# Mixer attention in another order: probabilities of heads 0 to 3 normalised earlier, two output tiles begun ahead of the last heads

### What does this kernel compute?

```python
def blocked_causal_attention(logits_fn, v):
    for q0, q1 in zip(edges[:-1], edges[1:]):        # 272 queries in blocks
        s = logits_fn(q0, q1).astype(jnp.float32)
        s = jnp.where(causal, s, -jnp.inf)
        p = jax.nn.softmax(s, axis=-1).astype(v.dtype)
        outs.append(jnp.einsum('bhqk,bkhd->bqhd', p, v[:, :q1]))

def ssd_mixer(z, xbc, dt_raw, conv_w, conv_b, dt_bias, a_log, d_skip, norm_g):
...
    y = y + d_skip.astype(f32)[:, None] * xs
    y = y.reshape(b, L, SSD_D) * jax.nn.silu(z.astype(f32))
    y = rms_norm(y.reshape(b, L, SSD_GROUPS, SSD_D // SSD_GROUPS), 1.0).reshape(b, L, SSD_D) * norm_g

def fox_mixer(q, k, v, f_raw, f_b):                  # heads 0 to 3
...
        s = jnp.einsum('bqhd,bkhd->bhqk', q[:, q0:q1], k[:, :q1]).astype(jnp.float32) * scale
        return s + (c[:, :, q0:q1, None] - c[:, :, None, :q1])

def mla_mixer(cq, ckv, k_rope, q_norm_g, w_uq, kv_norm_g, w_ukv, cos, sin):   # heads 4 to 7
...
```

### What does the change do?

Only the order of work and some banks are changed; every product and sum is the same.

- VectorE runs `finish(0)` and `finish(1)` ahead of `ssd_out(l, 2)` and `ssd_out(l, 3)`, then `finish(2)` and `finish(3)`; `masked(4)` and `masked(5)` follow, then the two reads of the state-space sums. The four last scalings stand ahead of `finish(6)` and `finish(7)`.
- TensorE multiplies the state-space sums after `turned` of heads 2 and 3 (not after heads 0 and 1), in banks 7 and 6. The results of the pairs go to banks 6, 7, 0, 1.
- After the third pair TensorE makes k = 0 to 5 of the output tiles 0 and 1, 12 matmuls, in banks 6 and 7; the other four follow the last pair, and the projection goes on with tile 2.
- ScalarE's list is put in the matching order.

```diff
@@ TensorE, out_projection
-            def out_projection(name, layer, k_tiles, rhs, T, n0=0, in_pairs=None):
+            def out_projection(name, layer, k_tiles, rhs, T, first=0, in_pairs=None):
...
-                for n in range(DT):
+                for n in range(first, DT):
@@ new constants
+        ATTENDED_BANKS = (6, 7, 0, 1)
+        SSD_SUM_BANKS = (7, 6)
+        EARLY_K = 6
@@ TensorE, attended: -b = 6 + p % 2, +b = ATTENDED_BANKS[p] (ScalarE the same)
@@ TensorE, mixer
+                To = after_mixer(l)
+                mixed = lambda k: tl(US, k, To, xview(To))
+                out_rest = []
                 for p in range(4):
                     for e in range(2):
                         turned(2 * p + e)
+                    if p == 1:
+                        eng.wait_ge(a2p, pe.nth(a2p))
+                        for g, b in enumerate(SSD_SUM_BANKS):
+                            eng.wait_ge(*freed(b))
+                            for k in range(2):
+                                m = mm(bank[b][:, 0:T], cm("ones"), tl(2, 2 * g + k, T), k == 0, k == 1, hold=k)
+                                if k:
+                                    m.then_inc(closing(b, "vector"), 1)
+                    if p < 3:
+                        eng.wait_ge(logits_masked, pe.nth(logits_masked, 6))
                     if p < 2:
-                        eng.wait_ge(logits_masked, pe.nth(logits_masked, 6))
                         logits(p + 2)
-                    if p == 0:
-                        eng.wait_ge(a2p, pe.nth(a2p))
-                        for g in range(2):
-                            eng.wait_ge(*freed(6 + g))
-                            for k in range(2):
-                                m = mm(bank[6 + g][:, 0:T], cm("ones"), tl(2, 2 * g + k, T), k == 0, k == 1, hold=k)
-                                if k:
-                                    m.then_inc(closing(6 + g, "vector"), 1)
                     attended(p)
-                eng.wait_ge(logits_masked, pe.nth(logits_masked, 6))
-                for b in (6, 7):
+                    if p == 2:
+                        eng.wait_ge(v2p, pe.nth(v2p))
+                        for n in range(2):
+                            eng.wait_ge(*freed(6 + n))
+                        for n in range(2):
+                            for k in range(EARLY_K):
+                                mm(bank[6 + n][:, 0:To], w(("mix_out", l, n, k)), mixed(k), k == 0, False)
+                            out_rest.append([w(("mix_out", l, n, k)) for k in range(EARLY_K, 8)])
+                for b in ATTENDED_BANKS[2:]:
                     eng.wait_ge(*freed(b))
-                eng.wait_ge(v2p, pe.nth(v2p))
-                To = after_mixer(l)
-                out_projection("mix_out", l, 8, lambda k: tl(US, k, To, xview(To)), To)
+                for n in range(2):
+                    for k in range(EARLY_K, 8):
+                        m = mm(bank[6 + n][:, 0:To], out_rest[n][k - EARLY_K], mixed(k), False, k == 7, hold=k == 7)
+                        if k == 7:
+                            m.then_inc(full["vector"][6 + n], 1)
+                out_projection("mix_out", l, 8, mixed, To, first=2)
@@ ScalarE, mixer
                 decays(3)
                 exps(2)
                 exps(3)
+                turned(0)
+                turned(1)
                 eng.wait_ge(v2a, a.nth(v2a))
                 act(arena[:, 2, 0:4, 0:T], arena[:, US, 0:4, 0:T], ACT.Square).then_inc(a.sig(a2p), 1)
-                turned(0)
-                turned(1)
+                exps(4)
+                attended(0)
+                exps(5)
                 turned(2)
-                exps(4)
                 turned(3)
-                exps(5)
-                attended(0)
-                turned(4)
-                exps(6)
-                turned(5)
-                exps(7)
                 eng.wait_ge(v2a, a.nth(v2a))
                 inverse_root(small[:, 0:2, 0:T], small[:, 0:2, 0:T], a2v)
+                exps(6)
                 attended(1)
+                exps(7)
+                turned(4)
+                turned(5)
+                attended(2)
                 turned(6)
                 turned(7)
-                attended(2)
                 attended(3)
 
             for l in range(DEPTH):
@@ VectorE, mixer
                 masked(2)
                 weighted(3)
                 masked(3)
+                finish(0)
+                finish(1)
                 ssd_out(l, 2)
                 ssd_out(l, 3)
-                finish(0)
-                finish(1)
-                for g in range(2):
-                    eng.wait_ge(full_for_vector[6 + g], v.nth(full_for_vector[6 + g]))
-                    nv.tensor_scalar(small[:, g, 0:T], bank[6 + g][:, 0:T], 1.0 / 256, EPS_LN, ALU.mult, ALU.add).then_inc(v.sig(free["vector"][6 + g]), 1)
+                finish(2)
+                finish(3)
+                masked(4)
+                masked(5)
+                for g, b in enumerate(SSD_SUM_BANKS):
+                    eng.wait_ge(full_for_vector[b], v.nth(full_for_vector[b]))
+                    nv.tensor_scalar(small[:, g, 0:T], bank[b][:, 0:T], 1.0 / 256, EPS_LN, ALU.mult, ALU.add).then_inc(v.sig(free["vector"][b]), 1)
                 nv.memset(cols[:, 59:60], 0.0).then_inc(v.sig(v2a), 1)
-                for h in range(2, 6):
-                    finish(h)
-                    masked(h + 2)
-                finish(6)
-                finish(7)
+                finish(4)
+                finish(5)
+                masked(6)
+                masked(7)
                 eng.wait_ge(a2v, v.nth(a2v))
                 for j in range(4):
                     nv.scalar_tensor_tensor(out=tl(US, j, T), in0=tl(US, j, T), scalar=pc(f"ssd_g{l}", j),
                                                  in1=small[:, j // 2, 0:T], op0=ALU.mult, op1=ALU.mult).then_inc(v.sig(v2p if j == 3 else vstep), 1)
+                finish(6)
+                finish(7)
 
             def ssd_out(l, j):
 
```

More of the change, by code:

```diff
@@ L1413, in attended @@
                 def attended(p):
-                    b = 6 + p % 2
+                    b = ATTENDED_BANKS[p]
                     vt = FV if p < 2 else MV
```

### What did one profiled run look like?

One profiled execution on the slowest core, in us unless ns is written; L12 is line 12 of the kernel. 1 busy time (PEld: TensorE's weight loads), 2 busy tenths in 40 slices (PEclk: granted clock), 3 DMA queues, 4 the chain that ended last, 5 costly groups with the idle time before them and its releaser, 6 DMA issues.

```text
span 2225.5 us, 40451 instructions
## 1 busy us (share of the span) xinstructions
PE 2076.9 (93%) x17526; PEld 1884.5 (85%) x17526; DVE 1186.7 (53%) x2199; ACT 899.0 (40%) x1307; POOL 710.3 (32%) x316
## 2 busy tenths in 40 slices
PE   3998998999889999999999898999999998989998
PEld 3786776889888888899999795899989997858897
DVE  6345555763673447635551755645165419437652
ACT  0443123553546335544333543333343334434543
POOL 0260002315573004146116540321651175203124
PEclk9999998999999999999999997999999999979999
DMA  8474442455343014554554340344445443314552
GB/s 329 193 299 185 154 147 102 172 190 188 133 152 133 2 58 160 187 187 154 179 176 171 115 151 1 134 176 179 174 143 179 172 171 114 114 38 151 188 187 80
DMA packets 49680, 340.48 MB, mean 153 GB/s; under 512 B 6368, under 2 KB 8416, under 8 KB 8672
## 3 DMA queue, kind: packets, MB, share of 16 engines
q1 hardware_dynamic: 49504, 337.90, 42.0%
HBM read 336.83 MB, written 1.05 MB: 152 GB/s over the span
## 4 chain that ended last, share of the span: by engine, by line
PE 79%; DVE 10%; ACT 4%; POOL 3%; issue 2%; DMA 2%; SPq 0%; ACTq 0%; POOLq 0%; DVEq 0%
PE bank L542 78%; DMA ada_ring<-ada 2%; POOL acc L2705 2%; POOL ring_low L2661 1%; DVE arena L1997 1%; DVE arena L2025 1%; PE bank L548 1%; ACT high L1512 1%; DVE arena_parts L2020 1%; DVE arena L1984 1%; DVE arena L2012 1%; DVE ZZ L2238 0%; DVE XX L2247 0%; DVE arena L2226 0%; DVE acc L2090 0%
## 5 line engine op out<-in xcount | busy, mean ns | idle before, releaser
L542 PE MATMUL bank<-arena_parts,high 128*128 128x272 f32 (+2 forms) x4512 | 1027.1, 315 | 51.1 <-ACT arena_parts L1537 27.7
L542 PEld LDWEIGHTS bank<-arena_parts,high 128*128 128x128 f32 x4512 | 748.9, 191 | 102.3 <-issue 37.7
L542 PE MATMUL bank<-arena_parts,ring_low 128*128 128x272 f32 (+2 forms) x2736 | 780.7, 288 | 0.0
L1512 ACT ACTIVATE high<-ring 128x2048 fp32r<-128x2048 f32 x237 | 453.1, 1914 | 623.2 <-PE bank L542 593.3
L2661 POOL TENSOR_TENSOR ring_low<-ring,high 128x2048 fp32r<-128x2048 f32 x105 | 485.1, 4624 | 605.6 <-ACT high L1512 605.6
L542 PEld LDWEIGHTS bank<-arena_parts,ring_low 128*128 128x128 f32 (+1 forms) x2736 | 522.6, 191 | 1.1
L2033 DVE TENSOR_TENSOR ring_low<-ring,high 128x2048 fp32r<-128x2048 f32 x132 | 304.1, 2304 | 180.1 <-ACT high L1512 180.1
L542 PE MATMUL bank<-hidden_high,high 128*128 128x256 f32 (+1 forms) x1056 | 303.2, 287 | 0.0
L542 PE MATMUL bank<-hidden_low,high 128*128 128x256 f32 (+1 forms) x1056 | 301.1, 285 | 0.0
L542 PE MATMUL bank<-hidden_high,ring_low 128*128 128x256 f32 (+1 forms) x1056 | 300.2, 284 | 0.0
L2661 POOL TENSOR_TENSOR hidden_low<-arena,hidden_high 128x256 fp32r<-128x256 f32 (+1 forms) x132 | 111.7, 849 | 574.9 <-DVE hidden_high L2049 574.9
(11 more groups left out here) (329 smaller groups left out, 2218.8 us busy)
## 6 DMA issues: line engine op xcount, KB each, us to landing
ring<-stream SPq DMA_DIRECT2D x269, 1024.0 KB, 4.8
ada_ring<-ada SPq DMA_DIRECT2D x48, 1024.0 KB, 5.8
con<-consts SPq DMA_DIRECT2D x1, 1542.5 KB, 10.9
con<-consts SPq DMA_DIRECT2D x1, 1040.0 KB, 6.8
arena<-xin SPq DMA_DIRECT2D x1, 1024.0 KB, 11.8
out<-arena SPq DMA_DIRECT2D x2, 512.0 KB, 2.9
prob_even<-consts SPq DMA_DIRECT2D x1, 384.0 KB, 11.5
par<-params SPq DMA_DIRECT2D x1, 272.5 KB, 9.5
```

Of the source, the lines that this page charges most:

```text
L542: ins = nc.tensor.matmul(o, l, r, start=start, stop=stop_, skip_group_check=True)
L1512: act(high[:, q % HIGHS], ring[:, s % RING], ACT.Copy).then_inc(a.sig(high_ready), 1)
```

### How long did it take before?

| what | value |
|---|---|
| median of 3 runs | 2227.22 us (2223.52 to 2236.03) |
| span of the profiled execution | 2225.5 us |
| TensorE matmuls busy | 2076.9 us (93%) |
| TensorE weight loads busy | 1884.5 us (85%) |
| VectorE busy | 1186.7 us (53%) |
| ScalarE busy | 899.0 us (40%) |
| GpSimd busy | 710.3 us (32%) |
| chain of work that ended last | PE 79%, DVE 10%, ACT 4%, POOL 3%, issue 2%, DMA 2% |

### What was expected?

TensorE in attention was taken as bound by VectorE and ScalarE handing over head pairs, then by its clock. Per mixer 1.8 + 1.05 + 5.0 + 0.5 = 8.3 us, less 0.8: 7.5, twice 15; 2227 - 15 is 2212 us, range 2203 to 2222.

### What happened to the run time?

Faster: a run takes 1.2% less time than it did.

| | before | changed |
|---|---|---|
| median | 2227.85 us (2223.52 to 2236.03, 4 runs) | 2198.0 us (2197.68 to 2206.99, 4 runs) |
| ratio | | 0.9878, 95% interval 0.9863 to 0.9893 |
| span of the profiled execution | 2225.5 us | 2196.1 us |
| mean granted clock of TensorE | 0.967 | 0.979 |

What follows compares the result with a forecast made beforehand.

Steps and rivals of the forecast that it cites:

- The first wait: Ahead of head 0 in each mixer: moving four VectorE operations from in front of it removes 1.8 us of 2.47 us.
- The waits for heads 2 and 3: Second head pair of each mixer: both heads are ready ahead of use, which removes the 1.05 us wait for head 3.
- The clock behind these waits: Two low-clock stretches of TensorE per mixer: 6.7 us come back if the clock stays up; three quarters, 5.0 us, counted.
- The clock behind the third wait: Third head pair: the 1.76 us wait stays, somewhat longer, and the clock falls as before; nothing counted for the clock.
- new waits: At the banks and the two late output tiles: about 0.8 us lost per mixer.
- The early output tiles: 12 early matmuls cover the wait for heads 6 and 7: 0.5 us per mixer against the longer third-pair wait.

### Why the prediction had the sign and the cause right and the size too small

The prediction was 2212 us, with a range from 2203 to 2222; the changed kernel took 2198.0 us, below the range, and 2203.1 us when timed again. It counted 15 us, and 27 us came in the first timing and 24 us in the second, which lies just inside the range.

**The main cause, as measured.** The change makes TensorE's waits in the two mixers shorter, and behind most of the shorter waits the granted clock stays at 2.4 GHz where it had fallen to 1.2 GHz. From the last state-space weighting of a mixer to the first matmul of the feed-forward part behind it, the two mixers together took 151.7 us before and 126.1 us after, 25.6 us less: for 18.0 us of this TensorE executes the same matmuls in less time (busy 130.7 us before, 112.7 us after, mean granted clock 0.84 and 0.83 before, 0.96 and 1.00 after), and 7.6 us are less waiting. That the clock, and not earlier data, gives the larger part of the 18.0 us was shown by adding useless work: six matmuls of constants were put into two waits of each mixer of the old kernel, with the order on the other engines unchanged and the awaited heads ready no sooner. It fell from 2227.5 to 2215.8 us (ratio 0.9952, 0.9936 to 0.9968), its mixers became 12.3 us shorter, and four blocks of logits of about 7.0 us took 4.41 us each. The rest of the 18.0 us, behind the third wait of each mixer, is read from the profiles only.

**The first wait: right.** The prediction said that taking four VectorE operations from in front of head 0 would shorten its wait of 2.47 us by 1.8 us; it became 0.70 us. With that one move alone the old kernel took 2217.8 us against 2227.5 us, and with that one move undone the new one took 2210.5 us against 2198.0 and 2203.1 us. The move is worth 7 to 13 us, of which the two waits are 3.5 us.

**The waits for heads 2 and 3: slightly low.** The prediction counted the wait of 1.05 us ahead of head 3 as removed, and it was; the 0.40 us ahead of head 2 went as well.

**The clock behind these waits: the right mechanism, sized too low.** In each mixer two stretches at 1.2 GHz were to give back 6.7 us if the clock stayed up, and the prediction counted three quarters of it, 5.0 us. From the last state-space weighting to the end of the second pair's product a mixer took 28.4 us before and 19.0 us after, 9.4 us less. The removed waits are 3.2 us of it (1.77, 0.40 and 1.05), so the clock gave 6.2 us. The same part of the second profile of the changed kernel gave 1.6 us less in one of its two mixers, where the clock fell once more behind the 0.70 us wait. The discount of a quarter had no row behind it, and cost 1.2 us in each mixer.

**The clock behind the third wait: the step that failed.** The prediction said that the wait for the third pair of heads stays, somewhat longer, that the clock falls there as before, and that this part brings 0.5 us less 0.8 us for new waits. It brought 2.6 us in the first mixer and 4.2 us in the second, from the end of the second pair's product to the first matmul of the feed-forward part (48.45 to 45.86 us, and 46.49 to 42.31 us); a second profile of the changed kernel gives the same. Of this the waits are 0.6 us in each mixer, for the wait became shorter, 1.76 to 1.32 us, and no new waits outweighed it. The other 2.0 and 3.6 us are TensorE's matmuls taking less time (busy 41.9 to 40.0 us, and 40.1 to 36.5 us). The old kernel ran low for some 10 us in each mixer here, from the last pairs into the start of the output projection (granted clock 0.71 and 0.77 in two windows of 10 us, 0.70 and 0.79 in the second mixer); the changed one ran low for 3.4 us in the first mixer and not at all in the second. This third low stretch was half as long again as each of the other two (6.7 us), and its price had been left out of the sum. Why the fall became shorter is open: no run shortens or fills this wait alone. With the early output tiles left out, this part was still shorter than in the old kernel, by 2.7 and 4.4 us in one profile and by 0.5 and 2.7 us in another, so the tiles alone don't explain it.

**The early output tiles: a smaller part than they look.** The prediction counted 0.5 us in each mixer for the tiles' cover of a wait. The change without them took 2206.3 us against 2203.1 us side by side, and 1.6 us more in the two mixers together, which is not clear of the noise (ratios to the old kernel 0.9902 to 0.9934 and 0.9875 to 0.9906). The waits of 0.71 us for the last pair stood in both.

**Added up:** 9.4 and 2.6 us are 12.0 us in the first mixer, 9.4 and 4.2 us are 13.6 us in the second: 25.6 us, against twice 7.5 us forecast. A second profile of the changed kernel gives 24.0 us. The range was too narrow on this side: it left no room for all three low stretches to go.

The Trainium skill, in "TensorE: Matmul & The Clock Gate", section "What's actually happening", describes a clock gate that follows how busy the engine has lately been and has two levels, 1.2 and 2.4 GHz. The traces agree on both: in the old kernel's first mixer, read in slices of 2 us, the granted clock is 0.50 or 1.00 and lies between only in the slices where it changes, and filling the waits with matmuls kept it at 1.00.

### What carries over to other kernels?

Price a wait of TensorE as its own length plus what the granted clock does to the work behind it: here a wait of 2.5 us was followed by a block of logits that took 6.0 to 7.6 us instead of 4.4 us. Look for the low stretches first, all of them, also where dense work follows; then for the wait ahead of each, and shorten it by letting the engine that feeds TensorE do the awaited piece ahead of pieces nobody waits for. Where a wait can't be shortened, matmuls on constants into a free bank are a cheap test of what the clock costs.

### What was not expected of the hardware?

The fall is not the same each time. Behind the wait of 2.47 us the logits of pair 2 took 5.99 to 7.57 us in four of four cases (two mixers each of the old kernel and of the changed kernel with heads 0 and 1 late). Behind a wait of 0.70 us they took 4.41 us in eight of ten and 6.00 us in two. Behind the third pair's wait, 1.76 us in the old order, the last pair's product took 1.98 us instead of 1.14 us in six of six; behind 1.32 us the 12 early matmuls of the changed kernel took 7.35 and 7.32 us in the first mixer and 5.45 us both times in the second (where they are 256 columns wide and not 272), with the same order of instructions ahead of them. It isn't the mixer that decides: with heads 0 and 1 normalised late the same 12 matmuls took 5.77 us in the first mixer, at a granted clock of 1.00, and 6.72 us in the second. And with the first fall avoided by normalising heads 0 and 1 early in the old kernel, the same waits for heads 2 and 3 were followed by 4.41 and 6.00 us of logits, where the kernel before shows 7.14 and 7.08 us. So one profile shows which waits are dangerous but not how often. One such fall more is what makes the second mixer of the changed kernel 62.88 us long in its second profile and 61.29 us in the first.
